# Four quadrants of TensorE for both updates of a blocked triangular inverse, and 64x64 blocks for a state update

### What does this kernel compute?

```python
lower = jnp.where(strict, jnp.einsum("...id,...jd->...ij", kb, k) * decay, 0.0)
rhs = jnp.concatenate([v * beta, kb * jnp.exp(gc)[..., None]], -1)
sol = lax.linalg.triangular_solve(lower + jnp.eye(chunk, dtype=F32), rhs,
                                  left_side=True, lower=True, unit_diagonal=True)
u, w = sol[..., :dv], sol[..., dv:]

def step(s, inp):
    q_i, k_i, u_i, w_i, gc_i, a_i = inp
    v_new = u_i - jnp.einsum("bhck,bhkv->bhcv", w_i, s)
    o = (jnp.einsum("bhck,bhkv->bhcv", q_i * jnp.exp(gc_i)[..., None], s)
         + jnp.einsum("bhcs,bhsv->bhcv", a_i, v_new))
    g_last = gc_i[..., -1:]
    s = (s * jnp.exp(g_last)[..., None]
         + jnp.einsum("bhck,bhcv->bhkv", k_i * jnp.exp(g_last - gc_i)[..., None], v_new))
    return s, o
```

### What was edited?

A matmul of 64x64 uses one quadrant of the 128x128 array: its inputs' partitions choose the rows, its output's partitions the columns. Before, every set used two quadrants, chunk 0 with rows and columns 0 to 63 and chunk 1 with rows and columns 64 to 127, and the set for X was followed by the set for X_T. After, X_T and Y are kept on the other chunk's partitions, so that the matmuls for X cross from one half to the other while those for X_T stay; both sets are issued in alternation, into two banks. The set of level 0 now makes X and a moved X_T (24 matmuls for 12), with one more VectorE copy. At the last level, where only the transpose is wanted, one set turns the old inverse and another makes the increment, both on the chunk's own partitions (24 matmuls for 12), and VectorE copies the one, drains and adds the other. The state update becomes 6 matmuls of 64x64, one for each head, in place of 3 of 64x128 that also made blocks nobody reads. TensorE waits for both banks to be read before it writes either again.

```diff
+            def two_banks(event, first, second):
+                bank_free("X_ready0", X_count, event)
+                bank_free("X_ready1", X_count, event)
+                for i in range(H):
+                    for c in range(2):
+                        (to_0, lhs_0, rhs_0), (to_1, lhs_1, rhs_1) = first(c, i), second(c, i)
+                        at_0 = pe.matmul(ps_X[to_0, 0, i * C:(i + 1) * C], lhs_0, rhs_0, start=True, stop=True)
+                        at_1 = pe.matmul(ps_X[to_1, 1, i * C:(i + 1) * C], lhs_1, rhs_1, start=True, stop=True)
...
             def first_inverse(n):
                 pe.wait_ge(s["X_1_ready"], n + 1)
-                bank_free("X_ready0", X_count, (n, 0))
-                quadrants(ps_X[:, 0], lambda r, i: X_1[r, n % 2, i, :], lambda r, i: K["ident"][r, r]).then_inc(s["Z_done0"], 1)
+                def turned(c, i):
+                    r = rows_of[c]
+                    return r, X_1[r, n % 2, i, :], K["ident"][r, r]
+                def moved(c, i):
+                    r = rows_of[c]
+                    return crossed[c], K["ident"][r, r], X_1[r, n % 2, i, :]
+                two_banks((n, 0), turned, moved)
...
-                quadrants(ps_Y, lambda r, i: L[r, n % 2, l, i, :], lambda r, i: X[r, n % 2, i, :]).then_inc(s["Y_done"], 1)
+                        last = pe.matmul(ps_Y[crossed[c], i * C:(i + 1) * C], L[r, n % 2, l, i, :], X[r, n % 2, i, :],
+                                         start=True, stop=True)
...
+                def inverse(c, i):
+                    r = crossed[c]
+                    return rows_of[c], X_T[r, b, i, :], Y[r, b, i, :]
+                def inverse_turned(c, i):
+                    r = crossed[c]
+                    return r, Y[r, b, i, :], X_T[r, b, i, :]
+                def left_turned(c, i):
+                    r = rows_of[c]
+                    return r, X[r, b, i, :], K["ident"][r, r]
+                def right_turned(c, i):
+                    r = crossed[c]
+                    return rows_of[c], Y[r, b, i, :], X_T[r, b, i, :]
                 if l < last_level(n):
-                    quadrants(ps_X[:, 0], lambda r, i: turned[r, b, i, :], lambda r, i: Y[r, b, i, :]).then_inc(s["Z_done0"], 1)
-                quadrants(ps_X[:, 1], lambda r, i: Y[r, b, i, :], lambda r, i: turned[r, b, i, :]).then_inc(s["Z_done1"], 1)
+                    two_banks((n, l), inverse, inverse_turned)
+                else:
+                    two_banks((n, l), left_turned, right_turned)
...
-                for j in range(J):
-                    last = pe.matmul(ps_U[:, j * P:(j + 1) * P], k_decay[r, late(n), j * P:(j + 1) * P],
-                                     v_new[r, j * P:(j + 1) * P], start=True, stop=True)
+                for h in range(H):
+                    cols = slice(h * HD, (h + 1) * HD)
+                    last = pe.matmul(ps_U[rows_of[h % 2], h // 2 * HD:(h // 2 + 1) * HD], k_decay[r, late(n), cols],
+                                     v_new[r, cols], start=True, stop=True)
...
             def inverse_begun(n):
                 dve.wait_ge(s["Z_done0"], X_count[n, 0])
                 dve.tensor_copy(rows(X[:, n % 2]), ps_X[:, 0, 0:W]).then_inc(s["X_ready0"], 1)
+                dve.wait_ge(s["Z_done1"], X_count[n, 0])
+                dve.tensor_copy(rows(X_T[:, n % 2]), ps_X[:, 1, 0:W]).then_inc(s["X_ready1"], 1)
...
+                else:
+                    dve.tensor_copy(rows(XT[:]), ps_X[:, 0, 0:W]).then_inc(s["X_ready0"], 1)
+                    dve.wait_ge(s["Z_done1"], X_count[n, l])
+                    dve.drain()
+                    dve.tensor_tensor(rows(XT[:]), rows(XT[:]), ps_X[:, 1, 0:W], ALU.add).then_inc(s["X_ready1"], 1)
```

More of the change, by code:

```diff
@@ L1590, in stage_delta @@
         Y_order = [(k + a, l) for k in ROUNDS for a, l in turns if has(k + a, l)]
-        X_order = [(k + a, l) for k in ROUNDS for a, l in ((1, 0),) + turns if has(k + a, l) and l < last_level(k + a)]
+        X_order = [(k + a, l) for k in ROUNDS for a, l in ((1, 0),) + turns if has(k + a, l)]
         Y_count, X_count = ({e: i + 1 for i, e in enumerate(order)} for order in (Y_order, X_order))
-        XT_count = Y_count
+        crossed = [rows_of[1 - c] for c in range(2)]
         L_order = [(n, l) for n in range(STEPS) for l in range(1, last_level(n) + 1)]
@@ L1727, in first_masks @@
                 if n >= 2:
-                    pool.wait_ge(s["X_ready1"], XT_count[n - 2, 1])
+                    pool.wait_ge(s["X_ready1"], X_count[n - 2, 0])
                 pool.tensor_tensor(X_1[:, n % 2], L[:, n % 2, 0], ident[:].unsqueeze(1).to_broadcast([P, H, C]), ALU.add
@@ L1848, in bank_free @@
                     pe.wait_ge(s[ready], count[event] - 1)
+            def two_banks(event, first, second):
[6 more added lines that the diff above has]
+                        at_1 = pe.matmul(ps_X[to_1, 1, i * C:(i + 1) * C], lhs_1, rhs_1, start=True, stop=True)
+                at_0.then_inc(s["Z_done0"], 1)
+                at_1.then_inc(s["Z_done1"], 1)
             def first_inverse(n):
                 pe.wait_ge(s["X_1_ready"], n + 1)
-                bank_free("X_ready0", X_count, (n, 0))
-                quadrants(ps_X[:, 0], lambda r, i: X_1[r, n % 2, i, :], lambda r, i: K["ident"][r, r]).then_inc(s["Z_done0"], 1)
+                def turned(c, i):
[5 more added lines that the diff above has]
+                two_banks((n, 0), turned, moved)
             def lower_times_inverse(n, l):
@@ L1858, in lower_times_inverse @@
                 bank_free("Y_ready", Y_count, (n, l))
-                quadrants(ps_Y, lambda r, i: L[r, n % 2, l, i, :], lambda r, i: X[r, n % 2, i, :]).then_inc(s["Y_done"], 1)
+                for i in range(H):
+                    for c in range(2):
+                        r = rows_of[c]
+                        last = pe.matmul(ps_Y[crossed[c], i * C:(i + 1) * C], L[r, n % 2, l, i, :], X[r, n % 2, i, :],
+                                         start=True, stop=True)
+                last.then_inc(s["Y_done"], 1)
             def add_to_inverse(n, l):
                 b = n % 2
-                turned = X_1 if l == 1 else X_T
                 pe.wait_ge(s["Y_ready"], Y_count[n, l])
-                if l > 1:
-                    pe.wait_ge(s["X_ready1"], XT_count[n, l - 1])
+                pe.wait_ge(s["X_ready1"], X_count[n, l - 1])
+                def inverse(c, i):
[5 more added lines that the diff above has]
+                def left_turned(c, i):
+                    r = rows_of[c]
+                    return r, X[r, b, i, :], K["ident"][r, r]
+                def right_turned(c, i):
+                    r = crossed[c]
+                    return rows_of[c], Y[r, b, i, :], X_T[r, b, i, :]
                 if l < last_level(n):
-                    bank_free("X_ready0", X_count, (n, l))
-                    quadrants(ps_X[:, 0], lambda r, i: turned[r, b, i, :], lambda r, i: Y[r, b, i, :]).then_inc(s["Z_done0"], 1)
-                bank_free("X_ready1", XT_count, (n, l))
-                quadrants(ps_X[:, 1], lambda r, i: Y[r, b, i, :], lambda r, i: turned[r, b, i, :]).then_inc(s["Z_done1"], 1)
+                    two_banks((n, l), inverse, inverse_turned)
+                else:
+                    two_banks((n, l), left_turned, right_turned)
             def solved(n):
-                pe.wait_ge(s["X_ready1"], XT_count[n, last_level(n)])
+                pe.wait_ge(s["X_ready1"], X_count[n, last_level(n)])
                 pe.wait_ge(s["kv_ready"], n + 1)
@@ L2244, in inverse_begun @@
                 dve.tensor_copy(rows(X[:, n % 2]), ps_X[:, 0, 0:W]).then_inc(s["X_ready0"], 1)
+                dve.wait_ge(s["Z_done1"], X_count[n, 0])
+                dve.tensor_copy(rows(X_T[:, n % 2]), ps_X[:, 1, 0:W]).then_inc(s["X_ready1"], 1)
             def inverse_updated(n, l):
-                x, x_T, first = rows(X[:, n % 2]), rows(X_T[:, n % 2]), rows(X_1[:, n % 2])
+                x, x_T = rows(X[:, n % 2]), rows(X_T[:, n % 2])
+                dve.wait_ge(s["Z_done0"], X_count[n, l])
                 if l < last_level(n):
-                    dve.wait_ge(s["Z_done0"], X_count[n, l])
                     dve.tensor_tensor(x, x, ps_X[:, 0, 0:W], ALU.add).then_inc(s["X_ready0"], 1)
-                dve.wait_ge(s["Z_done1"], XT_count[n, l])
-                dve.tensor_tensor(x_T if l < last_level(n) else rows(XT[:]), first if l == 1 else x_T, ps_X[:, 1, 0:W], ALU.add
-                                  ).then_inc(s["X_ready1"], 1)
+                    dve.wait_ge(s["Z_done1"], X_count[n, l])
+                    dve.tensor_tensor(x_T, x_T, ps_X[:, 1, 0:W], ALU.add).then_inc(s["X_ready1"], 1)
+                else:
+                    dve.tensor_copy(rows(XT[:]), ps_X[:, 0, 0:W]).then_inc(s["X_ready0"], 1)
+                    dve.wait_ge(s["Z_done1"], X_count[n, l])
+                    dve.drain()
+                    dve.tensor_tensor(rows(XT[:]), rows(XT[:]), ps_X[:, 1, 0:W], ALU.add).then_inc(s["X_ready1"], 1)
```

(2 more changed lines are left out.)

### What did one profiled run look like?

The page is one execution under the profiler, slowest core; times in us unless marked ns, Lnnn a source line. Parts: engine busy times, 40 slices in busy tenths (PEclk is TensorE's granted clock), DMA queues, the critical chain, the costliest instruction groups (busy, mean ns, idle before and its releaser), DMA issues. The chain is left out here.

```text
span 1244.3 us, 32297 instructions; the slowest of 8 cores (1222.7 to 1244.3 us)
## 1 busy us (share of the span) xinstructions
PE 1073.4 (86%) x13580; PEld 944.8 (76%) x13580; DVE 667.0 (54%) x1373; ACT 490.6 (39%) x1121; POOL 267.0 (21%) x489
## 2 busy tenths in 40 slices
PE   3589898989999556899999999986796779999994
PEld 1367777768999535899989899884466669999993
DVE  2466383763733443555555546534674477777334
ACT  0436163373324232233333434332464345555332
POOL 0010020100010254636353546422310010000000
PEclk9589899988999775899999999997898879999996
DMA  8847867535244102101112010002902315554521
GB/s 257 249 123 216 238 213 231 153 112 179 96 161 140 53 16 59 47 16 53 42 37 62 17 41 4 3 3 58 300 5 85 102 54 173 171 168 165 170 87 38
DMA packets 68815, 136.84 MB, mean 110 GB/s; under 512 B 11552, under 2 KB 36960, under 8 KB 68672
## 3 DMA queue, kind: packets, MB, share of 16 engines
q1 hardware_dynamic: 65344, 123.83, 32.5%
q10 hardware_dynamic: 2336, 8.46, 2.1%
q0 software_dynamic: 992, 2.50, 0.6%
HBM read 120.92 MB, written 13.95 MB: 108 GB/s over the span
## 5 line engine op out<-in xcount | busy, mean ns | idle before, releaser
L413 PE MATMUL ps_feature<-hT_high,w_in_high 128*128 128x512 f32 (+2 forms) x440 | 154.1, 350 | 6.2 <-DVE hT_low L600 5.3
L414 PE MATMUL ps_feature<-hT_low,w_in_high 128*128 128x512 f32 (+2 forms) x440 | 151.2, 344 | 0.0
L415 PE MATMUL ps_feature<-hT_high,w_in_low 128*128 128x512 f32 (+2 forms) x440 | 150.2, 341 | 0.0
L2439 PE MATMUL ps_own<-own_in_high,own_w_high 128*128 128x290 f32 (+1 forms) x416 | 127.2, 306 | 18.9 <-DVE own_w_low L2559 9.7
L2559 DVE TENSOR_TENSOR own_w_low<-const_ring,own_w_high 128x1024 fp32r<-128x1024 f32 x74 | 90.5, 1225 | 77.0 <-ACT own_w_high L2506 76.9
L1720 POOL TENSOR_TENSOR d_minus_L<-d_matrices,delta_level_T 128x384 f32<-128x384 f32 x100 | 98.0, 1002 | 147.6 <-DVE d_matrices L2239 147.6
L2440 PE MATMUL ps_own<-own_in_low,own_w_high 128*128 128x290 f32 (+1 forms) x416 | 124.4, 299 | 0.0
L2441 PE MATMUL ps_own<-own_in_high,own_w_low 128*128 128x290 f32 (+1 forms) x416 | 123.9, 298 | 0.0
L2506 ACT ACTIVATE own_w_high<-const_ring 128x1024 fp32r<-128x1024 f32 x74 | 78.2, 1059 | 94.6 <-PE ps_own L2441 57.3
L413 PEld LDWEIGHTS ps_feature<-hT_high,w_in_high 128*128 128x128 f32 x440 | 85.6, 195 | 17.0 <-issue 7.6
L2439 PEld LDWEIGHTS ps_own<-own_in_high,own_w_high 128*128 128x128 f32 x416 | 80.5, 194 | 22.0 <-issue 18.8
(11 more groups left out here) (384 smaller groups left out, 2443.4 us busy)
## 6 DMA issues: line engine op xcount, KB each, us to landing
const_ring<-in_w_ada SPq DMA_DIRECT2D x48, 512.0 KB, 7.3
w_in_ring<-in_w_in SPq DMA_DIRECT2D x45, 512.0 KB, 6.5
const_ring<-in_w_gate SPq DMA_DIRECT2D x22, 512.0 KB, 3.4
const_ring<-in_w_up SPq DMA_DIRECT2D x22, 512.0 KB, 3.3
const_ring<-in_w_down SPq DMA_DIRECT2D x22, 512.0 KB, 3.4
x_tile<-in_x_prompt ACTq DMA_DIRECT2D x16, 512.0 KB, 6.9
d_convT<-scratch_convT SPq DMA_DIRECT2D x16, 384.0 KB, 3.3
scratch_convT<-conv_sum SPq DMA_DIRECT2D x18, 256.0 KB, 2.6
```

The costliest lines, as they stand in the source:

```text
L413: pe.matmul(out, high[:, cols], h_high, start=(k == 0), stop=False)
L414: pe.matmul(out, high[:, cols], h_low, start=False, stop=False)
L415: last = pe.matmul(out, low[:, cols], h_high, start=False, stop=(k == DC - 1))
L2439: pe.matmul(out, high[:, cols], rhs_high(k), start=(k == 0), stop=False)
```

### How fast was the old version?

| of the profile, core 6 | |
|---|---|
| span of the 8 cores | 1222.7 to 1244.3 us |
| matmuls for X and X_T, first to last start | 488.4 to 844.6 us |
| 488 to 848 us: TensorE / VectorE / ScalarE / GpSimd busy | 345.49 / 189.15 / 132.87 / 166.42 us |
| 640 to 700 us: TensorE / VectorE / ScalarE / GpSimd busy | 58.39 / 32.20 / 23.71 / 29.40 us |
| granted TensorE clock, 640 to 700 us | 1.00 |
| length of a round (products of one round to those of the next, 640.29 to 660.74 us) | 20.45 us |
| VectorE addition to X or X_T, 128x384 | 0.55 us |
| additions to X, count | 66 |

### What happened to the run time?

Faster: a run takes 1.5% less time than it did.

The changed kernel takes 1227.84 us (median of 4 runs, 1225.29 to 1246.46) against 1245.28 us before: 17.4 us less, a ratio of 0.985 (0.983 to 0.988). The forecast was 1208 us with a range of 1194 to 1227 us. The longest run of each, 1246.46 us here and 1258.47 us before, fell into a slower state with a lower granted clock on some cores, and the ratio leaves it out.

The account below looks back on a forecast made before the run. TensorE was taken to bound the delta stage: 43 us from updates and 12 from state updates, less 2 for doubled sets, make 53 us; 16 taken back leaves about 37, so 1208 us, range 1194 to 1227 us.

Parts of the forecast that it names:

- The work that leaves TensorE: Delta stage: shorter updates and state updates, less the doubled sets, take 53 us off TensorE.
- an update in 0.75 us: Delta stage: the sets for X and X_T, interleaved, take about 0.75 us for 1.40, 66 times, 43 us less.
- a state update shorter by 0.38 us: Delta stage: 12 shorter instructions make a state update 0.55 us for 0.93, 32 times, 12 us less.
- the sets that double: First sets and last levels: matmuls double 34 times, some 0.05 us more each at the quicker pace, 2 us.
- the strongest way to the other side: Neighbours sharing array rows don't overlap: an update stays at 1.40 us, 34 sets of 0.70 us are added, 1257 us.
- What comes back: Delta stage rounds: TensorE's waits on other engines take back 1 us a round, 16 us, leaving about 37 us.
- a wait on ScalarE's copy: After the first inverse: an added VectorE operation delays ScalarE's copy of wT, so TensorE probably waits some 0.5 us.
- a longer wait on GpSimd: First inverse: TensorE's wait of 0.48 us for GpSimd grows when the sets ahead of it shrink.
- a granted clock of 1.00: Delta stage: TensorE's granted clock read as 1.00 in the 60 us from 640 us, with no term for a fall.

### Why was the prediction wrong?

**The work that leaves TensorE: right.** The prediction wanted an update in 0.75 us in place of 1.40, 66 times, and a state update shorter by 0.38 us, 32 times, less 2 us for the sets that double: 53 us. Measured are 0.77 us for an update, 0.56 for 0.93 us for a state update, and 46.3 us less busy time in the stage (297.1 for 343.4 us). On these two cores TensorE is also some 16 us longer at the lower clock, where work takes twice as long; half of that, an estimate of 8 us, makes the sum 54 us. Matmuls that go round the four quadrants do overlap, neighbours that share rows included, so the strongest way to the other side, in which they would not, did not come about.

**What comes back: the step that failed.** The prediction took back 1 us a round, 16 us, for a wait on ScalarE's copy and a longer wait on GpSimd, and for nothing else. Measured are 27.7 us more of idle time, and by the estimate 8 us for the clock. The two waits that it named came to 3.6 us and not 16: GpSimd 7.4 to 9.6 us, ScalarE 0 to 1.4 us. Waits for VectorE, for which it took nothing, rose from 3.2 to 8.5 us, and waits for a semaphore whose end the profile does not tell rose from 1.5 to 4.6 us. The largest part, 14.5 us (15.2 for 0.7), has nothing missing but TensorE's next instruction, and it was in no term of the sum.

**The main cause.** The change gains because TensorE has 46 us less to do. It gains only 17.4 us because 27.7 us of that come back as idle time, and the largest single part of them, 14.5 us, is that TensorE's code does not come as fast as four quadrants use it up. These stops lie 125 matmuls apart or whole multiples of that, where a new 16 KB piece of code begins: 99 of them on the 8 cores, 11 before, each ending 1.0 to 1.6 us after a piece was in. Three runs bear it out. With the same instructions in the old order, one set after the other, the stops shrank from 15.2 to 2.6 us while TensorE worked 35 us more, and the kernel took 1232.31 us, only 4.5 us above the changed one. With the loads of keys and values moved out of the rounds to the start of the stage, so that less stands between two pieces of code, the stops were 9.1 us and the changed kernel took 1218.64 us, 9.2 us less. The kernel before with the same move took 1247.12 us against 1247.65: no difference. Of the 17.4 us, then, some 5 are what is left of the alternation, and some 12 are the rest of the change, the 12.1 us that the kernel without alternation still gains. In that kernel's trace the state updates by blocks take TensorE 11.7 us less than before and the sets for X and X_T 5.9 us more; that the state updates are what gains there is likely, but they were not run alone.

The Trainium skill, "Runtime: NRT & Kernel Launch", section "Instruction fetch mechanics", says that code is refilled in blocks of 16 KiB, 256 instructions, fetched while the one ahead runs, and that the cost of a boundary is mostly hidden. The trace agrees on the block (one 16 KB packet for 257 instructions). On the cost it agrees for 57 of the 72 boundaries of the stage, which show no stop above 0.15 us; the other 15 cost 0.2 to 3.3 us each, 15.2 us together, and for the pace of this stage that measurement decides.

**The clock.** The prediction had a granted clock of 1.00 and nothing for its fall. Over 8 cores the median time at the lower level in the stage rose from 13.0 to 31.9 us; in the old order it is 15.4 us, with keys and values early 23.8 us. A part of it follows on stops: later than 40 us into the stage the median was 0 before and 10.2 us after, 0 in the old order and 1.7 us with keys and values early, and on the slowest core these stretches stand behind stops of 2.1, 2.8 and 3.3 us. The rest of the rise, to 24.0 us from 13.0, lies in the first 40 us, where only one of the 99 stops stands, and its cause stays open.

**What stays open.** With the loads moved and 40 instructions fewer in a round, the idle time put down to issue fell by 4.4 us more, but the stage stayed at 328 us, while the wait for ScalarE's copy of wT rose by 2.9 us. How much of the rest is still code and how much the chain through the other engines isn't told apart. An attempt to slow the supply alone, by more instructions that do nothing, cost 124 us in both kernels for their passing and told nothing.

### What carries over to other kernels?

When small matmuls are made to overlap better, count the instructions and not the array's time alone: here a piece of 125 matmuls that used to last 5 to 6 us came to be wanted every 4 to 5 us, in bursts faster than that, while one followed another by 3.3 us at best. Stops put down to issue at equal counts of instructions are the sign, and bulk loads in such a stage may be worth moving even where they cost nothing before. Before crediting a change, undo its parts one at a time: here the alternation, which saved most of TensorE's time, gave some 5 of 17 us.

### What was not expected of the hardware?

- Matmul instructions of 64x64 in float32 follow one another by 15 ns over four quadrants and by 29 ns over two. The Trainium skill, "TensorE: Matmul & The Clock Gate", section "Wait — 56ns, not 53.3ns?", has a floor of about 25 ns from start to start. Over four quadrants the timeline goes below it, and the measurement decides.
- Two sets one after the other, on different pairs of quadrants, mix at their border: the pair took 1.13 us where two on the same quadrants took 1.40 us.
- A wait on a semaphore that has long been reached is not free on TensorE's queue: 1512 such instructions (63 places of 24) cost 124 us, 82 ns each. Part of it is the clock: in the kernel before with them, TensorE was at the lower level for 125 us of the stage, for 13 without.
